# Twelve attention heads of the second block: the key's high half is copied later, and VectorE waits for all three copies of a head at once

## The chip, the cores and the metric

The kernel runs on one core of a Trainium2 chip. The metric is device time in microseconds (us) of one execution; lower is better. The core has TensorE (PE; its weight loads are shown apart as PEld), VectorE (DVE), ScalarE (ACT), GpSimd (POOL) and SyncE (SP), which run their own instruction streams and meet at semaphores.

## The reference, cut to what matters

Two transformer-like blocks of two layers each, run one after the other on 512 tokens of width 1024, all in float32. The change lies in the mixer of the second block:

```python
qa = _rope(qa.reshape(bsz, seq, A_Q_HEADS, HEAD_DIM), cos, sin)      # 8 query heads, 2 key heads
ka = _rope(ka.reshape(bsz, seq, A_KV_HEADS, HEAD_DIM), cos, sin)
oa, _ = _banded_attention(qa, ka, va, A_WINDOW, a_sink)
...
qb = _rope(qb.reshape(bsz, seq, B_HEADS, HEAD_DIM), cos, sin)        # 12 heads in 3 groups,
kb = _rope(kb.reshape(bsz, seq, B_HEADS, HEAD_DIM), cos, sin)        # each with a key of its own
for g, (window, dil) in enumerate(B_GROUPS):
    o, lse = _dilated_attention(qb[:, :, hs], kb[:, :, hs], vb[:, :, hs], window, dil)
...
s = jnp.einsum('nqkgd,nskd->nkgqs', qj.astype(jnp.float32) * scale, kj)
```

## The kernel before, in words

Every float32 product is made from rounded parts: `hi` is a value rounded to the narrower type fp32r, `lo` is the value less `hi`. A dense product is three matmuls (L546 to L548). The weights are streamed in units of 128x1024; GpSimd forms each unit's low half (L519) after TensorE has given a slot back (L514).

In the second block's attention the scores take two matmuls instead (L774, L775), since a head is only 64 wide and 128 rows are there. A *stack* tile holds the high half of a head in 64 rows and the same head's low half (query), or the high half again (key), in the other 64. For a query head `n` there is one tile, `stack[4 + n % 2]`. For the key there are two: one with the high half in both halves of the rows, one with the low half in both. ScalarE makes the high halves (a copy that rounds: L1901, L1931, L1935, semaphore `stack_hi`); VectorE makes the low halves by a subtraction (`stack_low`, L1519, semaphore `stack_lo`).

Heads 0 to 7 are those of `qa`; they share two keys that are stacked before the attention starts, so each needs one copy and one subtraction. Heads 8 to 19 are those of `qb`; each needs three copies (query; key in its own rows; key in the other rows) and three subtractions (query; key twice).

The attention runs as a software pipeline over 80 tasks, four query blocks (128 queries each) for each of the 20 heads, so head n has the tasks 4n to 4n+3. Each engine has its own loop over `it`:

- TensorE in iteration `it`: the scores of task it+1 (L774, L775) into one of three banks; a filler, one or two quarters of a dense tile (six matmuls a quarter, L546 to L548); the transposes of the probabilities of task it-2 (L785); probabilities times values of task it-3 (L793). The transposes of task i wait for the exponentials of i and for VectorE's output copy of i-3; the scores of task j wait for VectorE to have read the scores of j-3.
- VectorE in iteration `it`: reads the scores of task it and finds their maximum (L1164); copies out the output of task it-4 (L1181, L1183); then its side work: in some iterations a rotated tile (L1505, L1506, L1507, L1512), and in it = 4n-4 the query's `stack_low` of head n, in it = 4n-3 the key's.
- ScalarE in iteration `it`: the exponentials of task it (L1731), the stack copies, the copy of the transposed probabilities of task it-2 to SBUF (L1740, `pT`), and in some iterations the evacuation of a gate tile (L1914). At it = 4n-5 it makes the query's and the first key copy of head n, at it = 4n-4 the second key copy.

The head's scores can't start before all its parts stand: TensorE waits for both counters ahead of L774. In the code `other(r)` is the other 64 rows, and `head_2` names the parts and the count `need` that `stack_hi` has reached when all the copies of the head are made.

The order of each engine's work is fixed by these loops; rotated tiles fall in iterations 3, 7, 14, 18, 25, 29, 36, 40, 47, 51, 58 and 61, and gate tiles in 11, 21, 32, 43, 54, 65, 69, 72, 76 and 80. The whole attention runs twice, once a layer.

Of the kernel before, what the change touches and what calls it, by code (L numbers as in the profile page):

```python
# [25 lines left out]
ACT = mybir.ActivationFunctionType  # L26
# [19 lines left out]
A_QH, A_KVH, HD = 8, 2, 64  # L46
# [84 lines left out]
def build(nc, xt, weights, cols, k1, k2, relb, pos_row, pos_col, pt, out):  # L131
    ctx = ExitStack()
    with ctx:
# [191 lines left out]
        rope_done = sem("rope_done")  # L325
# [11 lines left out]
        stack_hi = sem("stack_hi")  # L337
# [91 lines left out]
        def head_2(l, n):  # L429

            if n < A_QH:
                return [(aq[n // 2], stack[4 + n % 2], None)], slice(64 * (n % 2), 64 * (n % 2) + 64), L + 17 * l + 5, 48 * l + 5 + n
            m = n - A_QH
            c, p = m // 2, m % 2
            return ([(bq[c], stack[4 + p], None), (bk[c], stack[2 * p], stack[2 * p + 1])], slice(64 * p, 64 * p + 64),
                    L + 17 * l + 5 + 2 * (c + 1), 48 * l + 15 + 3 * m)

        def other(r):
            return slice(64 - r.start, 128 - r.start)

        TASKS = {("1", l): tasks_1(1 - l % 2, l) for l in range(L)}
# [97 lines left out]
        def _(pe):  # L539
# [223 lines left out]
            def attention(l, ts, slots, fill):  # L763
                n = len(ts)
                for it in range(-1, n + 3):
                    if it + 1 < n:
                        t = ts[it + 1]
                        pe.wait_ge(stack_hi, t.more["stacked"])
                        pe.wait_ge(stack_lo, t.more["stacked"])
                        if q.s >= 3:  # L770
                            pe.wait_ge(s_free, q.s - 2)
                        lq, kh, kl = t.maps[0]
                        s_ap = ps[:, S_BANK[q.s % 3], 0:t.n]
                        nc.tensor.matmul(s_ap, lq, kh, start=True, stop=False)  # L774
                        nc.tensor.matmul(s_ap, lq, kl, start=False, stop=True).then_inc(s_done, 1)  # L775
                        q.s += 1
                    if it >= 0:
                        fill(it)
                    if 0 <= it - 2 < n:
                        i, t = it - 2, ts[it - 2]  # L780
                        pe.wait_ge(exp_done, t.s0 + 1)
                        if i >= 3:
                            pe.wait_ge(o2_ready, n * l + i - 2)
                        for kb in range(t.n // P):
                            last = nc.tensor.transpose(ps[:, TO_BANK[i % 3], kb * P:(kb + 1) * P],  # L785
                                                       slots(i)[0][i % 4][:, kb * P:(kb + 1) * P], ident)
                        last.then_inc(t_done, 1)
                        q.task += 1
                    if 0 <= it - 3 < n:
                        i, t = it - 3, ts[it - 3]  # L790
                        pe.wait_ge(pt_ready, t.id + 1)
                        for kb, v in enumerate(t.vs):
                            last = nc.tensor.matmul(ps[:, TO_BANK[i % 3], 0:64], slots(i)[1][t.id % 2][:, kb * P:(kb + 1) * P], v,  # L793
                                                    start=(kb == 0), stop=(kb == len(t.vs) - 1))
                        last.then_inc(pv_done, 1)
# [9 lines left out]
            for l in range(L):  # L805
                a, b = in_buf[l], 1 - in_buf[l]
                A, B = (hi[a], lo[a]), (hi[b], lo[b])
                need = q.chunk
# [69 lines left out]
                need = q.chunk  # L878
                q.chunk += NC_
                dense(8, A, NC_, need, (4, turn_last))  # L880
                need = q.chunk
# [53 lines left out]
            for l in range(L):  # L935
                need = q.chunk
# [8 lines left out]
                for tb in range(NTB):  # L945
                    if tb:
                        pe.wait_ge(md_turned, NTB * l + tb)
                    k = slice(32 * tb, 32 * tb + 32)
# [37 lines left out]
                need = q.chunk  # L986
# [3 lines left out]
                need = q.chunk  # L990
# [20 lines left out]
        def _(dve):  # L1011
# [486 lines left out]
            for l in range(L):  # L1498
# [15 lines left out]
                def stack_low(src, high, low, r, n_high):  # L1514

                    dve.wait_ge(stack_hi, n_high)
                    to = (low, low) if low is not None else (high,)
                    for dst, rows in zip(to, (other(r), r)):
                        V.tensor_tensor(dst[rows, :], src[r, :], high[r, :].bitcast(F32), ALU.subtract).then_inc(stack_lo, 1)  # L1519
# [3 lines left out]
                for kv in range(A_KVH):  # L1523
                    r = slice(64 * kv, 64 * kv + 64)
# [7 lines left out]
                def dilated(it):  # L1532

                    for k, kind in enumerate(FILL_KIND):
                        if FILL_END[k] + 1 == it and kind == "R":
                            j = FILL_KIND[:k].count("R")
                            rope_tile((bq, bk)[j % 2][j // 2], B_RES[j // 4])
                        elif FILL_END[k] + 1 == it:
                            q.tile += 1
                            q.unit += 1  # L1540
                    n = it // 4 + 1
                    if 2 <= n < A_QH + 12 and it % 4 in (0, 1):
                        parts, r, ropes, need = head_2(l, n)
                        if it % 4 < len(parts):
                            dve.wait_ge(rope_done, ropes)
                            stack_low(*parts[it % 4], r, need - len(parts) + it % 4 if len(parts) > 1 else need)

                attention(l, TASKS["2", l], slots_2, dilated)
                q.tile += N_CHAIN + N_COMBINE
                q.unit += N_CHAIN + N_COMBINE  # L1550
# [80 lines left out]
        def _(act):  # L1631
            q = Seq()
            A_ = nc.scalar.activation
# [83 lines left out]
                        A_(slots(i)[1][t.id % 2][:, 0:t.n], ps[:, TO_BANK[i % 3], 0:t.n], ACT.Copy).then_inc(pt_ready, 1)  # L1717
                    side(it)

            def attention(ts, slots, stacks, side):  # L1720
                n = len(ts)
                for it in range(n + 3):
                    if it < n:
                        t, s = ts[it], ts[it].s0
                        act.wait_ge(s_free, s + 1)
                        if t.kind == "sink":
                            q.sink += 1
                            act.wait_ge(ngm_ready, q.sink)
                            A_(esk(s), t.more["sink"], ACT.Exp, bias=ngm(s))
                        p_ap = slots(it)[0][it % 4][:, 0:t.n]  # L1730
                        A_(p_ap, p_ap, ACT.Exp, bias=t.more.get("m", ngm(s)), scale=-1.0,  # L1731
                           accum_out=t.more.get("d", rsum(s))).then_inc(exp_done, 1)
                        q.s += 1
                    stacks(it)
                    if 0 <= it - 2 < n:
                        i, t = it - 2, ts[it - 2]
                        act.wait_ge(t_done, t.id + 1)
                        if t.id >= 2:
                            act.wait_ge(pv_done, t.id - 1)
                        A_(slots(i)[1][t.id % 2][:, 0:t.n], ps[:, TO_BANK[i % 3], 0:t.n], ACT.Copy).then_inc(pt_ready, 1)  # L1740
                    side(it)
# [8 lines left out]
            for l in range(L):  # L1750
# [4 lines left out]
                if l == 0:  # L1755
                    for qb in range(NTB):
                        off, n = P * (qb * (qb + 1) // 2), P * (qb + 1)
# [135 lines left out]
            for l in range(L):  # L1893
# [4 lines left out]
                def stack_high(src, high, low, r):  # L1898

                    for rows in (r, other(r)) if low is not None else (r,):  # L1900
                        A_(high[rows, :], src[r, :], ACT.Copy).then_inc(stack_hi, 1)  # L1901
# [9 lines left out]
                def gate(j):  # L1911

                    tile_ready()
                    A_(gate_s[j][:, :], ps[:, BANK[q.tile], :], ACT.Identity,  # L1914
                       bias=pcol("b_gate", l, 8 * (j % 2) + j // 2)).then_inc(free(), 1)

                def gates(it):
                    for k, kind in enumerate(FILL_KIND):
                        if FILL_END[k] + 1 == it and kind == "G":
                            gate(FILL_KIND[:k].count("G"))  # L1920
                        elif FILL_END[k] + 1 == it:
                            q.tile += 1
                            q.unit += 1

                def stacks(it):
                    n = (it + 5) // 4
                    if it % 4 == 3 and n < A_QH + 12:
                        parts, r, ropes, _ = head_2(l, n)
                        act.wait_ge(rope_done, ropes)
                        for src, high, low in parts:  # L1930
                            A_(high[r, :], src[r, :], ACT.Copy).then_inc(stack_hi, 1)  # L1931
                    elif it % 4 == 0 and A_QH <= it // 4 + 1 < A_QH + 12:
                        parts, r, _, _ = head_2(l, it // 4 + 1)
                        src, high, _ = parts[1]
                        A_(high[other(r), :], src[r, :], ACT.Copy).then_inc(stack_hi, 1)  # L1935

                attention(TASKS["2", l], slots_2, stacks, gates)

                def turned_high(c):
                    act.wait_ge(o_turned, 6 * l + c + 1)  # L1940
# [220 lines left out]
```

## Time and profile before

| | |
|---|---|
| median of 3 runs | 3050.86 us (3050.35 to 3057.0) |
| profiled execution | 3057.0 us, its span 3055.3 us |
| mean granted TensorE clock | 0.981 |
| PE busy | 2970.9 us, 97% |
| DVE, ACT, POOL busy | 1318.7, 830.5, 1363.7 us |
| second block's attention, layer 0 / layer 1 | about 1438 to 1637 us / 2280 to 2477 us of the span |

The span is from the first to the last instruction. Busy is the time in which an engine had an instruction running. All times of rows are in us from the start of the span.

### The profile page before, as it was taken

How to read it: one execution, taken by the hardware profiler on the slowest of the kernel's cores; microseconds unless marked ns; L12 is line 12 of the kernel's file. 1: busy time of each engine (PE TensorE's matmuls, PEld its weight loads, DVE VectorE, ACT ScalarE, POOL GpSimd, SP SyncE). 2: the span in 40 equal slices, each digit the busy share in tenths (PEclk: the TensorE clock that was granted, in tenths of full speed). 3: DMA queues.
4: the chain of work that ended last, by engine and by line, in shares of the span. 5: the costliest groups of instructions: out<-in, count | busy, mean ns of one | idle time of the engine just before them, and what ended most of it. 6: DMA issues, size and time to landing. Idle time of an engine off the chain costs nothing.

```text
span 3055.3 us, 40868 instructions
## 1 busy us (share of the span) xinstructions
PE 2970.9 (97%) x14132; PEld 2429.4 (80%) x14132; DVE 1318.7 (43%) x3089; ACT 830.5 (27%) x1855; POOL 1363.7 (45%) x924
## 2 busy tenths in 40 slices
PE   8999999999999999999999999999999999999998
PEld 6777788887777788878888768888688888688885
DVE  4475434244483525244773531112347735311123
ACT  3354212122363312121553230001225532310012
POOL 4221555554222555555233645555353336355552
PEclk9898999999999999999999999999999999999999
DMA  7312555565323565555333645556453336455562
GB/s 249 101 63 85 186 195 193 195 201 178 97 84 108 180 193 193 193 197 186 104 125 120 211 155 194 194 183 203 138 186 111 118 118 216 156 193 193 186 200 89
DMA packets 136522, 494.18 MB, mean 162 GB/s; under 512 B 15280, under 2 KB 15536, under 8 KB 136112
## 3 DMA queue, kind: packets, MB, share of 16 engines
q0 software_dynamic: 66240, 241.20, 24.6%
q1 hardware_dynamic: 68544, 245.40, 24.2%
q10 hardware_dynamic: 1584, 5.46, 0.5%
q8 instruction: 104, 1.70, 0.2%
q14 instruction: 50, 0.41, 0.0%
HBM read 489.90 MB, written 2.10 MB: 161 GB/s over the span
## 4 chain that ended last, share of the span: by engine, by line
PE 93%; DVE 3%; ACT 1%; issue 1%; DMA 1%; POOL 0%; ACTq 0%; POOLq 0%; DVEq 0%
PE ps L546 25%; PE ps L547 25%; PE ps L548 25%; PE ps L724 3%; PE ps L747 2%; PE ps L793 2%; PE ps L673 1%; PE ps L737 1%; PE ps L675 1%; PE ps L674 1%; PE ps L785 1%; PE ps L931 1%; PE ps L774 1%; DMA w_hi<-weights 1%; PE ps L775 1%
## 5 line engine op out<-in xcount | busy, mean ns | idle before, releaser
L546 PE MATMUL ps<-hi,w_hi 128*128 128x512 f32 x3216 | 1272.9, 396 | 16.3 <-DVE lo L1078 8.8
L547 PE MATMUL ps<-hi,w_lo 128*128 128x512 f32 x3216 | 1259.7, 392 | 0.0
L548 PE MATMUL ps<-lo,w_hi 128*128 128x512 f32 x3216 | 1259.7, 392 | 0.0
L519 POOL TENSOR_TENSOR w_lo<-w_raw,w_hi 128x1024 fp32r<-128x1024 f32 x460 | 1107.0, 2407 | 136.7 <-DMA w_hi<-weights 127.0
L514 POOL DMA_DIRECT2D w_hi<-weights x460 | 261.1, 568 | 1510.3 <-PE ps L548 1380.6
L546 PEld LDWEIGHTS ps<-hi,w_hi 128*128 128x128 f32 x3216 | 608.6, 189 | 168.6 <-issue 34.7
L548 PEld LDWEIGHTS ps<-lo,w_hi 128*128 128x128 f32 x3216 | 607.9, 189 | 129.5
L547 PEld LDWEIGHTS ps<-hi,w_lo 128*128 128x128 f32 x3216 | 609.1, 189 | 118.4
L1858 ACT ACTIVATE ps<-hb,col 128x512 f32<-128x512 f32 x88 | 68.6, 782 | 381.2 <-DVE hb L1107 381.2
L1608 DVE SCALAR_TENSOR_TENSOR x<-x,ps 128x512 f32<-128x512 f32 x64 | 43.9, 688 | 287.1 <-PE ps L548 287.1
L1971 ACT ACTIVATE sq<-ps 128x512 f32<-128x512 f32 x64 | 38.2, 597 | 466.0 <-PE ps L548 466.0
L1260 DVE TENSOR_TENSOR x<-x,ps 128x512 f32<-128x512 f32 x64 | 43.8, 687 | 231.4 <-PE ps L548 231.4
L1107 DVE TENSOR_TENSOR hb<-ps,rx 128x512 f32<-128x512 f32 x88 | 60.1, 686 | 187.4 <-PE ps L548 174.4
L1602 DVE SCALAR_TENSOR_TENSOR ps<-ps,sq 128x512 f32<-128x512 f32 x64 | 44.7, 698 | 214.0 <-ACT sq L1971 148.0
L1038 DVE TENSOR_TENSOR lo<-ps,hi 128x512 fp32r<-128x512 f32 x108 | 74.7, 691 | 76.3 <-ACT hi L1641 76.3
L1164 DVE CUSTOM_DVE_ANT_0 pr<-ps,kc 128x128 f32<-128x128 f32 (+2 forms) x160 | 64.9, 405 | 66.8 <-PE ps L775 63.9
L1731 ACT ACTIVATE pr<-pr,small 128x128 f32<-128x128 f32 (+2 forms) x160 | 78.6, 491 | 43.7 <-DVE small L1164 43.2
L673 PE MATMUL ps<-w_hi,hi 128*128 128x384 f32 (+2 forms) x256 | 87.3, 341 | 2.7 <-issue 1.4
L1641 ACT ACTIVATE hi<-ps 128x512 fp32r<-128x512 f32 x108 | 64.7, 599 | 88.2 <-DVE ps L1602 54.7
L793 PE MATMUL ps<-v,pT 128*128 128x64 f32 x608 | 85.7, 262 | 0.8 <-ACT pT L1740 0.6
L675 PE MATMUL ps<-w_hi,lo 128*128 128x384 f32 (+2 forms) x256 | 86.4, 337 | 0.0
L674 PE MATMUL ps<-w_lo,hi 128*128 128x384 f32 (+2 forms) x256 | 86.3, 337 | 0.0
(329 smaller groups left out, 3230.1 us busy)
## 6 DMA issues: line engine op xcount, KB each, us to landing
w_raw<-weights SPq DMA_DIRECT2D x460, 512.0 KB, 3.5
w_hi<-weights POOLq DMA_DIRECT2D x460, 512.0 KB, 3.8
x<-xt SPq DMA_DIRECT2D x8, 256.0 KB, 10.2
out<-x SPq DMA_DIRECT2D x8, 256.0 KB, 2.1
kc<-k ACTq DMA_DIRECT2D x1, 1345.5 KB, 5.8
bias<-relb ACTq DMA_DIRECT2D x2, 512.0 KB, 5.1
bias<-relb ACTq DMA_DIRECT2D x1, 1024.0 KB, 4.8
praw<-pt ACTq DMA_DIRECT2D x2, 512.0 KB, 3.4
```

Of the source, the lines that this page charges most:

```text
L514: pool.dma_start(whi[s][:, :], weights[i * RING + s]).then_inc(w_hi_in[s], 16)
L519: nc.gpsimd.tensor_tensor(wlo[s][:, :], raw[s][:, :], whi[s][:, :].bitcast(F32), ALU.subtract).then_inc(w_split, 1)
L546: nc.tensor.matmul(out_ap, w[0], xx[0], start=first, stop=False)
L547: nc.tensor.matmul(out_ap, w[1], xx[0], start=False, stop=False)
L548: return nc.tensor.matmul(out_ap, w[0], xx[1], start=False, stop=last)
L673: nc.tensor.matmul(o, xh, whi[slot][:, w], start=(u == 0 and k == 0), stop=False)
L674: nc.tensor.matmul(o, xh, wlo[slot][:, w], start=False, stop=False)
L675: last = nc.tensor.matmul(o, xl, whi[slot][:, w], start=False, stop=(u == n_units - 1 and k == per - 1))
L724: nc.tensor.matmul(ps[:, S_BANK[q.s % 3], 0:t.n], lq, rk, start=True, stop=True).then_inc(s_done, 1)
L793: last = nc.tensor.matmul(ps[:, TO_BANK[i % 3], 0:64], slots(i)[1][t.id % 2][:, kb * P:(kb + 1) * P], v, start=(kb == 0), stop=(kb == len( ...
L1038: V.tensor_tensor(dst[1][:, i, :], src, dst[0][:, i, :].bitcast(F32), ALU.subtract).then_inc(lo_ready, 1)
L1731: A_(p_ap, p_ap, ACT.Exp, bias=t.more.get("m", ngm(s)), scale=-1.0, accum_out=t.more.get("d", rsum(s))).then_inc(exp_done, 1)
```

## The change

Four edits, all in the second block's attention:

1. TensorE's wait for `stack_hi` ahead of each task's scores is dropped (80 a layer); that for `stack_lo` stays.
2. VectorE's `stack_low` of each of the two parts of a head waits until `stack_hi` has reached `need`, the count after all three copies, where before the query's waited for the first copy and the key's for the second. For heads with one part nothing changes in the count.
3. ScalarE's copies move from between the exponentials and `pT` to the end of the iteration, behind `pT` and the gate tile.
4. At it = 4n-5 ScalarE now copies the query alone; both key copies are made at it = 4n-4.

```diff
-                        pe.wait_ge(stack_hi, t.more["stacked"])
                         pe.wait_ge(stack_lo, t.more["stacked"])
...
                         if it % 4 < len(parts):
                             dve.wait_ge(rope_done, ropes)
-                            stack_low(*parts[it % 4], r, need - len(parts) + it % 4 if len(parts) > 1 else need)
+                            stack_low(*parts[it % 4], r, need)
...
-            def attention(ts, slots, stacks, side):
+            def attention(ts, slots, side):
...
                         q.s += 1
-                    stacks(it)
                     if 0 <= it - 2 < n:
                         i, t = it - 2, ts[it - 2]
...
-                def stacks(it):
                     n = (it + 5) // 4
-                    if it % 4 == 3 and n < A_QH + 12:
-                        parts, r, ropes, _ = head_2(l, n)
-                        act.wait_ge(rope_done, ropes)
-                        for src, high, low in parts:
-                            A_(high[r, :], src[r, :], ACT.Copy).then_inc(stack_hi, 1)
-                    elif it % 4 == 0 and A_QH <= it // 4 + 1 < A_QH + 12:
-                        parts, r, _, _ = head_2(l, it // 4 + 1)
-                        src, high, _ = parts[1]
-                        A_(high[other(r), :], src[r, :], ACT.Copy).then_inc(stack_hi, 1)
+                    if 2 <= n < A_QH + 12 and it % 4 in (3, 0):
+                        parts, r, ropes, _ = head_2(l, n) if it % 4 == 3 else head_2(l, it // 4 + 1)
+                        k = (it + 1) % 4
+                        if k < len(parts):
+                            act.wait_ge(rope_done, ropes)
+                            stack_high(*parts[k], r)
```

`stack_high` is there before: it copies to the rows `r`, and for a key also to the other rows.

## Rows read from the trace of the kernel before

**Rows 1.** Waits of TensorE in 1438:1680 (total, times, longest)
```profile
PE ps L793 <- ACT pT L1740: 0.3, 1, 0.3
```

**Rows 2.** Timeline, head 8 (start, duration, engine, line)
```profile
1511.40 0.61 ACT L1931 ACTIVATE stack<-bq 64x512 fp32r<-64x512 f32 x1
...
1511.92 0.61 ACT L1931 ACTIVATE stack<-bk 64x512 fp32r<-64x512 f32 x1
...
1512.84 0.69 DVE L1519 TENSOR_TENSOR stack<-bq,stack 64x512 fp32r<-64x512 f32 x1
...
1514.64 0.49 ACT L1740 ACTIVATE pT<-ps 128x384 f32<-128x384 f32 x1 [0.39 <-PE ps L785]
...
1515.26 0.28 DVE L1181 TENSOR_SCALAR aq<-ps,small 128x64 f32<-128x64 f32 x1 [0.57 <-PE ps L793]
...
1515.50 2.42 POOL L519 TENSOR_TENSOR w_lo<-w_raw,w_hi 128x1024 fp32r<-128x1024 f32 x1
...
1518.91 1.40 DVE L1519 TENSOR_TENSOR stack<-bk,stack 64x512 fp32r<-64x512 f32 x2
...
1521.30 0.36 PE L774 MATMUL ps<-stack,stack 128*128 128x256 f32 x1
```

**Rows 3.** Timeline, head 9
```profile
1526.62 0.69 ACT L1914 ACTIVATE sq<-ps,kc 128x512 f32<-128x512 f32 x1
...
1526.95 3.77 DVE L1519 TENSOR_TENSOR stack<-bk,stack 64x512 fp32r<-64x512 f32 x2
1527.05 2.39 POOL L519 TENSOR_TENSOR w_lo<-w_raw,w_hi 128x1024 fp32r<-128x1024 f32 x1
...
1531.32 0.36 PE L774 MATMUL ps<-stack,stack 128*128 128x256 f32 x1
```

**Rows 4.** Timeline, head 12
```profile
1557.46 0.49 ACT L1740 ACTIVATE pT<-ps 128x384 f32<-128x384 f32 x1 [0.30 <-PE ps L785]
...
1562.76 0.31 PE L774 MATMUL ps<-stack,stack 128*128 128x128 f32 x1
```

**Rows 5.** Timeline, head 14
```profile
1577.49 0.40 ACT L1731 ACTIVATE pr<-pr,small 128x128 f32<-128x128 f32 x1 [1.44 <-DVE small L1164]
...
1577.52 0.33 PE L793 MATMUL ps<-v,pT 128*128 128x64 f32 x2
...
1577.66 0.31 PE L774 MATMUL ps<-stack,stack 128*128 128x128 f32 x1
...
1577.80 0.27 PE L775 MATMUL ps<-stack,stack 128*128 128x128 f32 x1
...
1580.74 2.40 POOL L519 TENSOR_TENSOR w_lo<-w_raw,w_hi 128x1024 fp32r<-128x1024 f32 x1
...
1581.54 0.31 PE L774 MATMUL ps<-stack,stack 128*128 128x128 f32 x1
```

**Rows 6.** Timeline, head 16
```profile
1594.80 0.28 ACT L1740 ACTIVATE pT<-ps 128x128 f32<-128x128 f32 x1
...
1595.73 2.40 POOL L519 TENSOR_TENSOR w_lo<-w_raw,w_hi 128x1024 fp32r<-128x1024 f32 x1
...
1600.57 0.30 PE L774 MATMUL ps<-stack,stack 128*128 128x128 f32 x1 [1.91 <-issue]
```

**Rows 7.** Timeline, first tasks of layer 0
```profile
1438.57 0.36 PE L774 MATMUL ps<-stack,stack 128*128 128x256 f32 x1 [2.57 <-ACT v L1699]
...
1439.31 0.63 PE L546 MATMUL ps<-hi,w_hi 128*128 128x512 f32 x1
...
1443.58 0.33 PE L774 MATMUL ps<-stack,stack 128*128 128x384 f32 x1
```

**Rows 8.** Timeline, first tasks of layer 1
```profile
2280.45 0.36 PE L774 MATMUL ps<-stack,stack 128*128 128x256 f32 x1 [2.57 <-ACT v L1699]
...
2281.11 0.39 PE L546 MATMUL ps<-hi,w_hi 128*128 128x512 f32 x1
...
2283.88 0.33 PE L774 MATMUL ps<-stack,stack 128*128 128x384 f32 x1
```

More of the change, by code:

```diff
@@ L1923, in gates @@
                             q.unit += 1
-                def stacks(it):
                     n = (it + 5) // 4
-                    if it % 4 == 3 and n < A_QH + 12:
-                        parts, r, ropes, _ = head_2(l, n)
-                        act.wait_ge(rope_done, ropes)
-                        for src, high, low in parts:
-                            A_(high[r, :], src[r, :], ACT.Copy).then_inc(stack_hi, 1)
-                    elif it % 4 == 0 and A_QH <= it // 4 + 1 < A_QH + 12:
-                        parts, r, _, _ = head_2(l, it // 4 + 1)
-                        src, high, _ = parts[1]
-                        A_(high[other(r), :], src[r, :], ACT.Copy).then_inc(stack_hi, 1)
-                attention(TASKS["2", l], slots_2, stacks, gates)
+                    if 2 <= n < A_QH + 12 and it % 4 in (3, 0):
[4 more added lines that the diff above has]
+                            stack_high(*parts[k], r)
+                attention(TASKS["2", l], slots_2, gates)
                 def turned_high(c):
```

## The prediction

> **What bounds the kernel now.** I read the table of the page first: PE is busy 97% of the span, every other engine under half. So an edit can lengthen the kernel only where it makes TensorE idle, and can shorten it only where TensorE idles now. The waits of TensorE, restricted to the second block's attention, come next. Apart from the first task, TensorE lost 0.3 us to a late `pT` at the stage's end [rows 1] and 1.91 us ahead of the first scores of head 16 [rows 6]; layer 1 shows the same two. The profile calls the second one "issue", but the semaphore behind it is `stack_lo`: VectorE's last subtraction for head 16 ends just before. What is to be seen: TensorE is the bound, but at a head's first task it may be held by VectorE. I therefore laid out, from the timeline, for each of heads 8 to 19 four times: when `pT` of it = 4n-4 ended on ScalarE, when the key's `stack_low` ended, when GpSimd's L519 ran, and when the head's scores started.
>
> **Edit 1, the dropped wait.** The counter on `stack_hi` was always full long before that on `stack_lo`, so it never bound. As an instruction it costs nothing visible: two 64-column matmuls L793 are followed by L774, which has the waits ahead, after 0.14 us, and one 128-column L774 by L775, with no wait ahead, after 0.14 us too [rows 5]. I take 0. Bound for a gain: the resolution of these rows, 0.02 us for 160 dropped waits, 3 us. Bound for a loss: 0.
>
> **Edit 3, the place of the copies.** `pT` no longer stands behind one or two copies. TensorE waited for a `pT` only at the stage's end, where no copy stands ahead [rows 1], so this gains 0. For heads 2 to 7 the one copy comes 0.3 to 0.7 us later; VectorE takes it up an iteration later and TensorE four iterations later: 0.
>
> **Edits 2 and 4, the cost.** For heads 8 to 19, VectorE at it = 4n-4 now can't start the query's `stack_low` before ScalarE has finished both key copies, which stand behind `pT` of task 4n-6 (and a gate tile at 32 and 72). That `pT` waits for TensorE's transposes, so it can't come earlier. Two copies in a row take 1.13 us (1511.40 to 1512.53) [rows 2]. Queued behind the waiting `stack_low` on VectorE are the maximum of task 4n-3, an output copy, the rotated tile if there is one (29 and 61), and the key's two subtractions, for which TensorE waits.
>
> *Head 8.* `pT` ends at 1515.13, the copies at 1516.26. GpSimd's L519 runs from 1515.50 to 1517.92 [rows 2], and a subtraction beside it does not advance: the key's pair for head 9, begun 0.1 us before an L519, took 3.77 us instead of 1.40 and ended 1.28 us after it [rows 2, 3], that is, one subtraction of 0.6 and one of 0.7 after the release. So the query's ends at about 1518.5, where before it ended at 1513.53. From there to the end of the output copy VectorE needs 1.44 us (1513.53 to 1515.54 less 0.57 idle), and then 4.77 us for rotated tile and key's pair (to 1520.31) [rows 2]: 1524.7. TensorE would have started head 8 at 1521.30 [rows 2]: 3.4 us late. Without the L519 it would be 1516.26 + 0.69 + 1.44 + 4.77 = 1523.2: 1.9 late.
>
> The Trainium skill, "GPSIMD Engine Reference", section Key points, says that GpSimd shares its SBUF interfaces with VectorE, with contention for VectorE instructions that have two SBUF inputs. The rows agree (3.77 us beside L519, 1.40 alone); by this rule the sum for head 8 is the larger one.
>
> *Head 9.* `pT` ends at 1526.60, the gate takes 0.69, the copies end at 1528.4, inside the L519 that ends at 1529.44; query 1530.05, maximum and output copy 0.8 (an estimate: the 1.44 of head 8 less what only a task with a sink needs), key's pair 1.40: 1532.3 against 1531.32 [rows 3]: 1.0. In layer 1 this L519 comes a little earlier, and 0.2 is left; I keep 1.0 as the larger end.
>
> *Heads 10 to 13: covered.* For head 12: `pT` ends 1557.95, copies 1559.1, query 1559.8, then 0.8 and 1.40: 1562.0, with TensorE due at 1562.76 [rows 4]: 0, with 0.7 to spare. Head 10's query already waits behind a rotated tile, and heads 11 and 13 have more room.
>
> *Head 14.* The exponentials (1577.49, about 0.5 with the read of the sum), `pT` 0.3, copies 1.13: 1579.4; query 1580.1; maximum and output copy of the now shorter tasks 0.55 (estimated down from the 0.8); the key's pair would start at 1580.7, together with the L519 from 1580.74 to 1583.14, and end 1.28 after it: 1584.4, against 1581.54 [rows 5]: 2.9. Without L519 1582.1: 0.6. *Head 15*, by the same sum, has the second subtraction caught: 2.2 (0.3 without).
>
> *Head 16.* `pT` ends 1595.08, copies 1596.2, inside the L519 to 1598.13; query 1598.7; maximum and output copy 0.5; 4.77: 1604.0, against 1600.57 [rows 6]: 3.4. Without: 1596.2 + 0.69 + 0.5 + 4.77 = 1602.2: 1.6. TensorE now idles there already, so all of it shows. *Heads 17 and 18* have the query's subtraction caught in an L519: 1.9 and 0.9 (0 without). *Head 19* has a gate ahead and no L519: 1.0 either way.
>
> After each stall TensorE is later by that amount, and GpSimd's L519, which follows TensorE's release of a slot, with it; so the next head's sum holds in the shifted frame, and the stalls add.
>
> Sum of a layer: 3.4 + 1.0 + 2.9 + 2.2 + 3.4 + 1.9 + 0.9 + 1.0 = 16.7 us; two layers 33.4. Without any L519 effect: 1.9 + 0 + 0.6 + 0.3 + 1.6 + 0 + 0 + 1.0 = 5.4, two layers 10.8.
>
> **The clock.** TensorE sat idle 2.57 us ahead of the first task in both layers. In layer 0 the dense matmuls after it took 0.63 us, at the lower clock of 1.2 GHz, and the third task began 5.01 us after the first [rows 7]; in layer 1 they took 0.39 us and it began 3.43 us after [rows 8]. So such a gap costs 1.6 us in one of two cases. The forecast makes three of that size a layer (heads 8, 14, 16): 3 x 2 x 1.6 / 2 = 5 us. Bounds: 0, and 16 us if every gap over 2 us (five a layer at most) pays it.
>
> **Total.** 33.4 + 5 = 38 us. Against the profiled execution, 3057.0 us, that is 3095; this execution lies 6.1 us above the median of the runs, which I take as the base: 3050.9 + 38 = 3089. The parts of the sum that depend on an L519 hitting within 0.3 us (heads 14, 15 and 9) make me take slightly less, 3087.
>
> **Rivals.**
> - *The order alone costs, GpSimd does not add.* The waits slide so that subtractions miss the L519s. Against it: they are 2.4 us long and TensorE sets both. Price: +10.8, 3062; anything up to 3070 counts here.
> - *Covered everywhere.* VectorE is busy 43% and heads 10 to 13 show room enough; if the key copies came earlier than I think, all would be like these: no change, 3051. Against it: head 16 has no room at all now [rows 6].
> - *Faster.* The dropped wait is worth its 0.02 us at 160 places and the late `pT` vanishes: -3.6, 3047. It decides only if the query's wait costs nothing at heads 8 and 16; the queue behind it speaks against.
> - *Stalls breed.* The late output copies also hold the transposes of the same iterations, and each gap lowers the clock: 33.4 + 16 plus some 1 us at four heads, 3104 and more. For: at it = 62 the transposes come within 1 us of it.
> - *The change does not do what it says*: if the count `need` were reached at the first copy, nothing would wait. By the code it is reached at the third.
>
> **How the numbers follow.** Chances: forecast (3070 to 3102) 0.71, order alone 0.14, covered 0.06, faster 0.03, more than 3102 0.06. The range 3060 to 3103 takes the first two and their bounds. A measurement of this kernel tells 0.2% (6 us) from no change; by the cases: faster 0.03, same 0.06, slower 0.91.
>
> **What would show it.** Right: in the changed profile VectorE's query `stack_low` idles on ScalarE's key copies (about 24 times, 1.5 to 3.5 us each); gaps of about 3 us ahead of L774 at heads 8, 14 and 16 and about 2 at 15 and 17; none at 10 to 13; nothing changed outside the two attention stages but the clock. The attention of layer 0 grows by 17 to 20 us. Wrong: if subtractions and L519 no longer meet, or ScalarE reaches the key copies before the transposes that I hold it to.

## The result, and the profile after

| | before | after |
|---|---|---|
| median of 4 runs | 3053.93 us (3050.35 to 3060.85) | 3108.62 us (3099.79 to 3115.08) |
| ratio, 95% interval | | 1.0166 (1.0139 to 1.0194) |
| profiled execution, its span | 3057.0, 3055.3 us | 3108.27, 3106.6 us |
| mean granted TensorE clock | 0.981 | 0.974 |
| first to last scores of the attention, layer 0 / 1 | 192.8 / 191.3 us | 221.2 / 216.2 us |

The change costs 55 us of the medians; thirteen executions of the changed kernel lie between 3089.5 and 3115.1 us. The forecast was 3087 us with a range up to 3103, so the kernel is slower, as forecast, but by 22 us more. The two attention stages account for the whole growth of the span: 28.4 + 24.9 = 53.3 us of 51.3. (After the change one line fewer stands ahead of each name: L774 is now L773, L1519 is L1518, L785 is L784; the copies to `stack` are L1899.)

I read the waits of TensorE in the stage first, as before [rows 1]. This is the profile after, 1438 to 1672 us: total, times, longest.

```profile
PE ps L773 <- DVE stack L1518: 13.1, 7, 3.5
PE ps L773 <- ACT v L1698: 2.5, 1, 2.5
PE ps L784 <- DVE bq L1182: 1.8, 2, 0.9
PE ps L792 <- ACT pT L1738: 1.1, 5, 0.3
```

Where TensorE lost 1.9 us once ahead of a head's first scores, it now loses 13.1 us at seven, each time to a subtraction (an eighth, head 9, shows as small delays of the transposes and 0.3 us of idle time for `pT`). Next, all executions of L1518: durations (min/median/max), and what it sat idle for.

```profile
L1518 DVE TENSOR_TENSOR stack<-bk,stack x48: 682/686/3075, 1522.7 to 2516.7; 64x512 fp32r<-64x512 f32 x48
L1518 DVE TENSOR_TENSOR stack<-bq,stack x24: 684/687/2499, 1516.3 to 2514.8; 64x512 fp32r<-64x512 f32 x24
...
  ACT stack L1899: 81.4, 32
```

The subtraction takes 0.69 us, up to 3.08 beside something else, and VectorE idled 81 us in front of it, over the span, until a copy of ScalarE's ended. In the kernel before it idled for the copies 4.1 us:

```profile
  ACT stack L1901: 2.8, 2
  ACT stack L1931: 1.3, 2
```

The standstill itself, up to 3.1 us, is there before as well. Head 8 of layer 0 shows the whole chain; the rows answer to [rows 2]. Timeline: start, duration, engine, line.

```profile
1514.49 0.49 ACT L1738 ACTIVATE pT<-ps 128x384 f32<-128x384 f32 x1 [0.83 <-PE ps L784]
...
1514.88 1.27 ACT L1899 ACTIVATE stack<-bk 64x512 fp32r<-64x512 f32 x2
...
1515.36 2.40 POOL L519 TENSOR_TENSOR w_lo<-w_raw,w_hi 128x1024 fp32r<-128x1024 f32 x1
...
1516.25 2.06 DVE L1518 TENSOR_TENSOR stack<-bq,stack 64x512 fp32r<-64x512 f32 x1 [3.60 <-ACT stack L1899]
...
1521.68 1.04 DVE L1511 TENSOR_TENSOR bk<-tmp,tmp 128x512 f32<-128x512 f32 x1
...
1522.74 1.40 DVE L1518 TENSOR_TENSOR stack<-bk,stack 64x512 fp32r<-64x512 f32 x2
...
1524.20 0.58 PE L773 MATMUL ps<-stack,stack 128*128 128x256 f32 x1 [2.86 <-DVE stack L1518]
...
1524.79 0.63 PE L546 MATMUL ps<-hi,w_hi 128*128 128x512 f32 x1
```

The query's subtraction starts when the second key copy ends (1516.15). It runs into the L519 that began at 1515.36 and ends 0.55 us after it, at 1518.31; the forecast said 1518.5. The output copy, the rotated tile and the key's pair follow in order, and TensorE starts at 1524.20, 2.86 us idle. The last row is a dense matmul after the gap: 0.63 us, the lower of the clock's two levels (1.2 GHz), where it took 0.39 before [rows 8].

Head 14 is caught in another way: the query's subtraction goes free, the key's first one is hit.

```profile
1584.83 0.68 DVE L1518 TENSOR_TENSOR stack<-bq,stack 64x512 fp32r<-64x512 f32 x1 [1.83 <-ACT stack L1899]
...
1586.01 3.06 DVE L1518 TENSOR_TENSOR stack<-bk,stack 64x512 fp32r<-64x512 f32 x1
1586.14 2.37 POOL L519 TENSOR_TENSOR w_lo<-w_raw,w_hi 128x1024 fp32r<-128x1024 f32 x1
...
1589.84 0.48 PE L773 MATMUL ps<-stack,stack 128*128 128x128 f32 x1 [2.71 <-DVE stack L1518]
```

Head 16, beside [rows 6]:

```profile
1611.68 1.27 ACT L1899 ACTIVATE stack<-bk 64x512 fp32r<-64x512 f32 x2
...
1612.60 2.39 POOL L519 TENSOR_TENSOR w_lo<-w_raw,w_hi 128x1024 fp32r<-128x1024 f32 x1
...
1613.06 2.48 DVE L1518 TENSOR_TENSOR stack<-bq,stack 64x512 fp32r<-64x512 f32 x1 [5.59 <-ACT stack L1899]
...
1616.15 0.30 PE L784 MATMUL ps<-kc,pr 128*128 128x128 f32 x1 [0.90 <-DVE bq L1182]
...
1619.08 1.40 DVE L1518 TENSOR_TENSOR stack<-bk,stack 64x512 fp32r<-64x512 f32 x2
...
1620.53 0.47 PE L773 MATMUL ps<-stack,stack 128*128 128x128 f32 x1 [3.48 <-DVE stack L1518]
```

Here the output copy is late too, so the transposes (L784) idle 0.9 us before the scores idle 3.5. Last, the busy time and the granted clock (the figure before the last two: PEclk) in stretches of the stage, after the change:

```profile
core 0: us, PE busy (x) PEld busy (x) DVE busy (x) ACT busy (x) POOL busy (x), PEclk, DMA share, GB/s
1438.00:1521.00 83.00, 82.62 (x485) 72.01 (x485) 58.61 (x210) 42.69 (x131) 25.31 (x17) 0.98 0.34 114
1521.00:1584.00 63.00, 59.83 (x352) 51.50 (x351) 42.39 (x117) 33.08 (x90) 17.86 (x12) 0.97 0.31 101
1584.00:1640.00 56.00, 44.50 (x184) 35.69 (x184) 28.91 (x70) 19.44 (x64) 12.44 (x10) 0.79 0.23 76
```

and heads 14 to 16 before the change:

```profile
1576.00:1615.00 39.00, 36.98 (x207) 30.94 (x206) 29.77 (x81) 21.44 (x71) 13.75 (x10) 1.00 0.40 126
```

TensorE stood idle for 11.5 of those 56 us. The clock of 0.79 says that TensorE also ran part of its work at half speed, which was not so before. The question for the experiments is how much each of the two is worth, and what carries the stall.

### The profile page after: what moved, and what is told of

It reads as the page before. It is cut to its first block, busy times and chain, and to the rows that moved or that the text cites. A ratio compares the mean times of both kernels' runs of the same rounds, so it can differ in the third digit from the quotient of the medians.

```text
span 3106.6 us, 40866 instructions
## 1 busy us (share of the span) xinstructions
PE 2996.1 (96%) x14132; PEld 2447.6 (79%) x14132; DVE 1318.1 (42%) x3089; ACT 830.3 (27%) x1855; POOL 1363.8 (44%) x924
## 3 DMA queue, kind: packets, MB, share of 16 engines
q10 hardware_dynamic: 1584, 5.46, 0.5%
## 4 chain that ended last, share of the span: by engine, by line
PE 90%; DVE 4%; issue 3%; ACT 2%; DMA 1%; POOL 0%; ACTq 0%; DVEq 0%; POOLq 0%
PE ps L546 24%; PE ps L547 24%; PE ps L548 24%; PE ps L724 3%; PE ps L747 2%; PE ps L792 2%; PE ps L673 1%; PE ps L675 1%; PE ps L674 1%; PE ps L737 1%; PE ps L784 1%; PE ps L930 1%; PE ps L773 1%; PE ps L774 1%; DMA w_hi<-weights 1%
## 5 line engine op out<-in xcount | busy, mean ns | idle before, releaser
L546 PE MATMUL ps<-hi,w_hi 128*128 128x512 f32 x3216 | 1279.6, 398 | 16.4 <-DVE lo L1077 5.3
L519 POOL TENSOR_TENSOR w_lo<-w_raw,w_hi 128x1024 fp32r<-128x1024 f32 x460 | 1106.8, 2406 | 139.5 <-DMA w_hi<-weights 130.3
L792 PEld LDWEIGHTS ps<-v,pT 128*128 128x128 f32 x608 | 81.8, 194 | 10.2 <-ACT pT L1738 4.7
L773 PE MATMUL ps<-stack,stack 128*128 128x128 f32 (+2 forms) x160 | 59.1, 370 | 31.1 <-DVE stack L1518 26.2
## 6 DMA issues: line engine op xcount, KB each, us to landing
x<-xt SPq DMA_DIRECT2D x8, 256.0 KB, 10.2
```

What stands on the lines that cost most here:

```text
L519: nc.gpsimd.tensor_tensor(wlo[s][:, :], raw[s][:, :], whi[s][:, :].bitcast(F32), ALU.subtract).then_inc(w_split, 1)
L546: nc.tensor.matmul(out_ap, w[0], xx[0], start=first, stop=False)
```

## The experiments

Each ratio is to the kernel before on the same chip (medians of 3052.1 to 3054.3 us). A kernel's edit is against the changed kernel unless it says "before".

### 1 to 3: which of the edits costs

The first kernel keeps all edits but one: the query's subtraction waits for its own copy again.

```diff
-                            stack_low(*parts[it % 4], r, need)
+                            stack_low(*parts[it % 4], r, need - 2 if len(parts) > 1 and it % 4 == 0 else need)
```

> The changed kernel, but the query's subtraction waits for the first copy of its head alone, as in the kernel before; the key's two still wait for all three. Theory A (the whole cost comes from the query's subtraction that stands at the head of VectorE's queue until the key copies are made): the gaps ahead of the first scores of heads 8, 14 and 15 vanish, the one at head 16 is back at 1.9 us, and the time is 3052 to 3058 us. Theory B (the key copies' place behind pT costs by itself, since the key's subtractions get them late): gaps of about 1 us stay at heads 14 to 17 and the time is above 3065.

Measured: 3056.5 us against 3052.12, ratio 1.0010 (0.9999 to 1.0021). The waits of TensorE in the stage are down to

```profile
PE ps L773 <- DVE stack L1518: 2.7, 2, 1.9
```

The gap of 1.9 us at head 16 is back, and one of 0.8 us at head 17, which the expectation did not have, is new; the stages are 1.0 and 0.9 us longer than before. So the dropped wait on `stack_hi`, the copies' new place, and the query copied alone are together worth nothing that can be told from no change in the whole time; they were not measured one by one. The loss is in the query's wait for the key's copies.

The second adds only that wait to the kernel before, whose copies stand ahead of `pT` and whose first key copy is made an iteration earlier.

```diff
-                            stack_low(*parts[it % 4], r, need - len(parts) + it % 4 if len(parts) > 1 else need)
+                            stack_low(*parts[it % 4], r, need)
```

> The kernel before with one edit alone: both subtractions of a head wait for all three copies; the copies stay where they were, two at it = 4n-5 and the third at it = 4n-4, ahead of pT. Theory A (the wait costs by how late the third copy is, and here it is only 0.6 to 1.6 us later than the query's subtraction wants it): 3056 to 3064 us, a gap at head 14 of about 2 us and nothing at head 8. Theory B (the count alone is the cost wherever the copies stand): 3090 or more.

Measured: 3062.82, ratio 1.0037 (1.0025 to 1.0050), as by theory A. Two gaps in layer 0, at heads 14 and 16 (in layer 1 they are 2.0 and 2.3 us, with 0.9 at head 17):

```profile
1579.95 0.30 PE L774 MATMUL ps<-stack,stack 128*128 128x128 f32 x1 [2.03 <-issue]
...
1600.62 0.30 PE L774 MATMUL ps<-stack,stack 128*128 128x128 f32 x1 [1.95 <-issue]
```

The third is the changed kernel with the copies back between the exponentials and `pT`; both key copies are still made at it = 4n-4.

```diff
+                    stacks(it)
                     if 0 <= it - 2 < n:
                         i, t = it - 2, ts[it - 2]
```

> The changed kernel with the copies put back between the exponentials and pT (still one copy at it = 4n-5, two at it = 4n-4, and the full count). The two key copies then need not wait for TensorE's transposes. Theory A (the wait for the transposes behind which the copies stand is what makes them late): 3056 to 3066 us. Theory B (two copies in it = 4n-4 instead of one is enough): 3085 or more.

Measured: 3066.66, ratio 1.0048 (1.0032 to 1.0064), at the upper end of theory A; gaps of 2.5 (head 14), 1.9 (16) and 0.8 us (17) in layer 0. The same wait costs 11 us with one key copy left at 4n-4, 15 us with two of them ahead of `pT`, and 55 us with two behind it. The place of the copies is worth nothing alone (first kernel) and 40 us together with the wait: only with the wait does ScalarE's order reach the key's pair.

### 4 and 5: what the clock is worth

To tell the stall from the clock that falls after it, unused matmuls were put into TensorE's gaps of layer 0 and 1, ahead of the wait for the stack.

```diff
+        GAP_FILL = {32: 6, 56: 6, 60: 6, 64: 7}
...
-                        pe.wait_ge(stack_lo, t.more["stacked"])
                         if q.s >= 3:
                             pe.wait_ge(s_free, q.s - 2)
+                        for _ in range(GAP_FILL.get(it + 1, 0)):
+                            nc.tensor.matmul(ps[:, S_BANK[q.s % 3], :], ident, kc2[:, K2["cos"]:K2["cos"] + S], start=True, stop=True)
+                        pe.wait_ge(stack_lo, t.more["stacked"])
```

> The changed kernel with matmuls added that nobody uses: 6, 6, 6 and 7 of 128x512 ahead of the wait for stack_lo at the first task of heads 8, 14, 15 and 16 in each layer, written to the score bank that the scores then overwrite. They are 0.46 us each by the four of the kernel before's L800, so they fit in the gaps of 2.7 to 3.5 us. Theory A (about half of the loss is TensorE's lower clock after the gaps, not the gaps): the dense matmuls after heads 8, 14, 15, 16 take 0.39 us instead of 0.63, and the time falls by 15 to 24 us to 3080 to 3095. Theory B (the slow stretches cost little, the gaps carry the loss): 3100 to 3115.

Measured: 3107.24, ratio 1.0180 (1.0160 to 1.0199). This says nothing on the price of the clock, since the matmuls overran the gaps: the six of head 8 are shown as twelve and take 5.37 us where the gap was 2.86.

```profile
1521.37 5.37 PE L772 MATMUL ps<-kc,kc 128*128 128x512 f32 x12
1526.18 0.68 PE L776 MATMUL ps<-stack,stack 128*128 128x256 f32 x1
```

It does show that they hold the clock: 0.97 in 1584 to 1640, where it was 0.79. So the next kernel has half of them, 3, 3, 3 and 4.

```diff
-        GAP_FILL = {32: 6, 56: 6, 60: 6, 64: 7}
+        GAP_FILL = {32: 3, 56: 3, 60: 3, 64: 4}
```

> As the kernel with filled gaps, with 3, 3, 3 and 4 matmuls, since each of them turned out to be shown as two and to take 0.9 us: 2.7 us at heads 8, 14 and 15 and 3.6 us at head 16, as long as the gaps of the changed kernel. Theory A (about half of the loss is TensorE's lower clock after the gaps): the dense matmuls of heads 14 to 17 take 0.39 us, the first scores of each head start no later than in the changed kernel, and the time is 3082 to 3095. Theory B (the gaps carry the loss): 3100 to 3115.

Measured: 3085.9, ratio 1.0108 (1.0071 to 1.0144). Windows of this kernel in layer 0:

```profile
1521.00:1584.00 63.00, 62.40 (x369) 53.10 (x368) 42.67 (x119) 34.31 (x94) 19.94 (x14) 1.00 0.34 104
1584.00:1640.00 56.00, 52.26 (x251) 38.27 (x250) 33.72 (x87) 24.82 (x79) 15.69 (x11) 1.00 0.34 110
```

The stalls are still there, only filled, and the clock is at 1.00 in both. Layer 1 is not quite as clean: behind head 17, whose gap has no added matmuls, the clock fell once, from 2474 to 2478 us, and that cost 1.6 us. The attention stages take 210.0 and 209.3 us, 17.2 and 18.0 more than before, where the changed kernel takes 28.4 and 24.9 more. So the stalls are worth 17.2 + 16.4 = 33.6 us and the clock 11.2 + 8.5 = 19.7 us by the stages. By the medians the added matmuls give back 22.7 us (3108.62 less 3085.9, each on its own chip).

How late the scores of each head start in layer 0, step by step (us; "clock" is what was lost at the lower clock behind the head's gap, in the changed kernel; this reading is direct, and 0.5 us above the difference to the kernel with the clock held):

| head | 8 | 9 | 10 to 13 | 14 | 15 | 16 | 17 | 18 | 19 | sum |
|---|---|---|---|---|---|---|---|---|---|---|
| forecast | 3.4 | 1.0 | 0 | 2.9 | 2.2 | 3.4 | 1.9 | 0.9 | 1.0 | 16.7 |
| clock held | 3.1 | 1.1 | 0 | 2.9 | 2.9 | 3.2 | 2.0 | 0.9 | 1.2 | 17.2 |
| changed kernel, stall | 3.1 | 0.9 | 0 | 2.9 | 2.9 | 3.1 | 1.9 | 0.8 | 1.1 | 16.7 |
| changed kernel, clock | 1.6 | 0 | 0 | 2.8 | 2.9 | 2.8 | 1.6 | 0 | 0 | 11.7 |

In layer 1 of the changed kernel the same five gaps were followed by the lower clock. Against the kernel with the clock held it cost 1.3 us behind head 8, 1.5 behind 14, 1.6 behind 15, 2.6 behind 16 and 1.5 behind 17; head 9 was late by 0.3 us there.

### 6 and 7: what GpSimd's L519 adds

L519 was cut to 16 of its 1024 columns, once in the changed kernel and once in the kernel before.

```diff
-                nc.gpsimd.tensor_tensor(wlo[s][:, :], raw[s][:, :], whi[s][:, :].bitcast(F32),
+                nc.gpsimd.tensor_tensor(wlo[s][:, 0:16], raw[s][:, 0:16], whi[s][:, 0:16].bitcast(F32),
```

> The changed kernel with GpSimd's L519 cut from 1024 to 16 columns; the rest of the weights' low half stays at a zero written at the start, so it is left out of the products. Read against the same cut in the kernel before. Theory A (VectorE's subtractions stand still beside L519, and that carries over half of the gaps and, through them, of the slow clock): the gaps ahead of heads 8 and 16 are about 1.9 and 2.5 us, those ahead of 14 and 15 under 0.7, those of 17 and 18 vanish, and the difference to the kernel before with the same cut is 8 to 20 us. Theory B (the order of the waits alone makes the gaps): gaps as in the changed kernel and a difference of 40 us or more.

> The kernel before with the same cut of L519 to 16 columns (the weights' low half is left out of the products). Theory A: TensorE bounds it as before; the gap ahead of head 16 falls from 1.9 us to about 1, since the rotated tile's last step no longer stands still; 3044 to 3054 us. Theory B (GpSimd's L519 paces the whole kernel): below 3040.

Measured: 3051.43 (changed) and 3035.64 (before, same edit), ratios to the unedited kernel before 0.9997 (0.9983 to 1.0011) and 0.9944 (0.9927 to 0.9960). The change costs 15.8 us where L519 is short, 55 us where it takes 2.4. No subtraction of the cut changed kernel takes over 0.70 us, so none stands still:

```profile
L1522 DVE TENSOR_TENSOR stack<-bk,stack x48: 682/685/690, 1502.1 to 2458.5; 64x512 fp32r<-64x512 f32 x48
```

The gaps of layer 0 are 1.5 us at head 8 (1.9 was expected), 0.3 at 14, 15 and 17 (none was expected at 17), 0.45 at 19, and one large one, at head 16, after which the clock fell again:

```profile
1585.71 0.33 PE L777 MATMUL ps<-stack,stack 128*128 128x128 f32 x1 [3.19 <-DVE stack L1522]
...
1587.01 0.63 PE L550 MATMUL ps<-hi,w_hi 128*128 128x512 f32 x1
```

The stages are 7.1 and 6.9 us longer. Both figures are 1.6 us too low for what heads 8 to 19 lose, since the cut kernel before ran its first tasks at the lower clock in both layers and the cut changed kernel in neither: from head 7 on it is 8.7 and 8.5 us. Less some 1.6 us for the lower clock after head 16, about 7 us a layer are waits, where the forecast's sum without any L519 effect was 5.4.

The kernel before fell to 3035.64, by 18.6 us and not by at most 10. That number lies in the range of theory B. But GpSimd did not pace the kernel: in the unedited kernel before TensorE waits for L519 only 1.5 us in all. 11 us of the 18 by which the span shrank are idle time of TensorE. The largest part of what it waited for VectorE outside the attention is this, in the kernel before,

```profile
L1078 DVE SCALAR_TENSOR_TENSOR lo<-x,col,hi x32: 736/739/2891, 10.7 to 1001.3; 128x512 fp32r<-128x512 f32 x32
...
  PE ps L546: 8.8, 5
```

that is, the low half of the scaled input of the first block's products, another VectorE instruction with both tiles in SBUF. In the cut kernel none of the 32 takes over 0.75 us and TensorE doesn't wait for them, though it waits 6.3 us for L519's own unit instead. The other 7 us are busy time of TensorE (2970.9 to 2963.7 us); the granted clock is 0.983 instead of 0.981.

### 8: the queue order

In the kernel before, VectorE's subtractions go ahead of the rotated tile of the same iteration, so that the key's pair no longer has it in front.

```diff
                 def dilated(it):
+                    n = it // 4 + 1
+                    if 2 <= n < A_QH + 12 and it % 4 in (0, 1):
...
                     for k, kind in enumerate(FILL_KIND):
```

> The kernel before with VectorE's subtractions ahead of the rotated tile in the same iteration (they come together at it = 29, 36, 40 and 61). Theory A (the one gap inside the attention, 1.9 us ahead of head 16, is the key's subtractions standing behind the rotated tile): it vanishes in both layers, 3046 to 3052 us, 2 to 4 us below the kernel before. Theory B (the rotated tile then comes late and holds the fill bank or a later head): same or slower, 3052 to 3060.

Measured: 3061.94, ratio 1.0031 (1.0016 to 1.0047): no gain but a loss, a little above theory B's range. The earlier pair now meets L519, at two places in layer 0. VectorE's and GpSimd's rows there:

```profile
1507.64 3.60 DVE L1519 TENSOR_TENSOR stack<-bk,stack 64x512 fp32r<-64x512 f32 x2
...
1507.57 2.40 POOL L519 TENSOR_TENSOR w_lo<-w_raw,w_hi 128x1024 fp32r<-128x1024 f32 x1
...
1589.78 3.60 DVE L1519 TENSOR_TENSOR stack<-bk,stack 64x512 fp32r<-64x512 f32 x2
...
1590.43 2.39 POOL L519 TENSOR_TENSOR w_lo<-w_raw,w_hi 128x1024 fp32r<-128x1024 f32 x1
```

and the rotated tile behind it is late for what waits on it; the gap has moved to the transposes of head 16's neighbourhood.

```profile
1596.84 0.30 PE L785 MATMUL ps<-kc,pr 128*128 128x128 f32 x1 [1.51 <-DVE bq L1183]
```

The lower clock followed it, in both layers (0.50 in 1598 to 1601 us).

### 9 and 10: do the stalls add

Each kernel gives the query its early count back for one half of the heads; the other half keeps the full count.

```diff
-                            stack_low(*parts[it % 4], r, need)
+                            stack_low(*parts[it % 4], r, need - 2 if len(parts) > 1 and it % 4 == 0 and n >= 14 else need)
```

> The changed kernel with the query's early count given back to heads 14 to 19, so that only heads 8 to 13 have the long wait. Theory A (the clock falls cost most where gaps follow each other closely): a gap of 2.9 us at head 8 and of 0.3 at head 9 in each layer, one slow stretch behind each of 1.7 us, no gap at 14 and 15: 3060 to 3066 us. Theory B (each gap costs the same, with its clock): a sixth to a fifth of the 54 us, that is 3062 to 3065, and the other part 3095 to 3100; the two theories part in the next kernel and in the slow stretches that the profile shows.

Measured: 3067.74, ratio 1.0053 (1.0036 to 1.0071), 2 to 3 us above both theories: besides the stretch behind head 8, the clock fell behind head 16's gap of 1.9 us too. The second has `n < 14`.

> The changed kernel with the query's early count given back to heads 8 to 13, so that only heads 14 to 19 have the long wait. The gaps there are 2.7, 2.7, 4.4 (less the 1.9 of before), 1.4, 0.4 and 0.4 us, 10 in all a layer, 20 in both. Theory A (TensorE's clock stays low from head 14 to 17): 20 of gaps and 17 to 24 of clock, 3090 to 3100 us. Theory B (the clock falls once in two gaps of 2.6 us and costs 1.6 us, as forecast): 20 and 4 to 8, 3076 to 3082.

Measured: 3088.29, ratio 1.0117 (1.0083 to 1.0152), between the two theories. Its waits of TensorE in layer 0:

```profile
PE ps L773 <- DVE stack L1518: 10.2, 6, 3.5
PE ps L784 <- DVE bq L1182: 1.8, 2, 0.9
```

0.53% and 1.17% make 1.70%, where the whole change costs 1.66%, so within the intervals the two parts add. The waits do so exactly, with the 2.9 us of head 8: 2.9 + 10.2 = 13.1. The clock does not quite: the stages of the two kernels are 48.2 us longer together, against 53.3. With heads 14 to 19 alone the clock stayed up behind head 15, after the same 2.71 us of idle time, and behind head 17, in both layers.

### 11 and 12: the rotated tile in front of head 16

The last rotated tile of the stage stands in it = 61, in front of the key's pair of head 16. In both kernels it moves one iteration later.

```diff
-                        if FILL_END[k] + 1 == it and kind == "R":
+                        if FILL_END[k] + 1 + (k == 16) == it and kind == "R":
```

> The kernel before with the last rotated tile (it = 61) made one iteration later (it = 62), so that it no longer stands ahead of the key's subtractions of head 16. Theory A (the gap of 1.9 us ahead of head 16 is that queue on VectorE): it is gone in both layers and nothing else moves, 3.8 us less, 3046 to 3052 us, a ratio of about 0.9988. Theory B (the tile's 4 us of VectorE work hold TensorE wherever they stand at this point, as when the subtractions were put first): no gain or a loss.

Measured: 3055.5, ratio 1.0008 (0.9996 to 1.0021). The gap of 1.91 us [rows 6] is gone, and a new one stands where it does as much harm: the tile now delays a maximum, and TensorE waits for `pT`.

```profile
1598.41 0.43 PE L793 MATMUL ps<-v,pT 128*128 128x64 f32 x2 [1.46 <-ACT pT L1740]
```

The lower clock followed this gap of 1.5 us too (0.50 in 1600 to 1603 us), in both layers.

> The changed kernel with the same shift of the last rotated tile. Theory A (what TensorE pays for the long wait is the sum of what is queued behind the waiting subtraction on VectorE, and at head 16 the tile is 3 to 4 us of it): the gap of 3.5 us ahead of head 16 falls below 1 us, with its slow stretch; 3093 to 3102 us. Theory B (the gap at head 16 is set by the subtraction's end beside L519 alone): 3104 to 3112.

Measured: 3090.46, ratio 1.0120 (1.0098 to 1.0142), the 3.48 us ahead of head 16 gone. In the changed kernel the same move gives back 18 us by the medians (3108.62 less 3090.46, each on its own chip) and 14 by the stages, where 7 to 16 had been expected: what stands queued behind the waiting subtraction is part of the price.

## Why the prediction was off, step by step

- **The waits: right.** 16.7 us a layer was forecast; with the clock held 17.2 us were measured in layer 0 and 16.4 in layer 1 (18.0 less the 1.6 of the one fall of the clock). The eight heads that are late are the ones named, heads 10 to 13 are covered, and the query's subtraction ends within 0.2 us of the time worked out for head 8. VectorE's idle time ahead of the query's subtraction was longer than named: 1.6 to 5.6 us, at 22 of the 24 places, where 1.5 to 3.5 was said.
- **Single heads: two sizes off.** Head 15 lost 2.9 us, not 2.2: the first key subtraction was caught in L519, not the second. At heads 8 and 16 it was 3.1 instead of 3.4: the 4.77 us for rotated tile and key's pair, read at head 8 before the change, held 0.3 us in which the tile's last step stood beside L519 (1.32 us), and after the change it runs free (1.04 us). These cancel, and that the total came within 0.2 us is in part luck.
- **L519 more than doubles the loss: right in kind.** With it 55 us, without 15.8; the waits alone 33.6 us, against about 14 without it, where the forecast had 33.4 and 10.8. The rule that went with it holds as to the standstill. The Trainium skill, "SBUF — State Buffer", section Terms, says that the two engines take the shared ports by a lock for a whole instruction, and that the loser blocks fully; the trace agrees as to the blocking (3.06 us: L519's 2.37 and 0.56 more after it). In the Trainium skill, "SBUF — State Buffer", the section "SBUF: two separate sides" adds that whoever starts first has the lock; by the records this was not so at head 14, where the subtraction began 0.13 us ahead of L519 and still stood, while L519 kept its 2.37 us.
- **The dropped wait and the place of the copies, at 0: right as a sum.** 1.0010 (0.9999 to 1.0021) for all of them together; no run has one of them alone.
- **The clock: the step that failed.** The term was 3 gaps a layer, each paying 1.6 us in one of two cases: 5 us. Measured: 20 us by the stages, up to 23 by the medians. In both layers all five stalls paid (8, 14, 15, 16, 17), none was spared; in layer 0 three of them paid 2.8 to 2.9 us and not 1.6, in layer 1 one paid 2.6. So the attention of layer 0 grew by 28.4 us, where the forecast had named 17 to 20 as its sign. Both numbers came from the first tasks alone [rows 7, 8], where one of two paid, and paid 1.6. How long the low clock lasts is read from the dense matmuls after the gap; this is head 16, whose scores started at 1620.53:

```profile
1621.98 0.63 PE L548 MATMUL ps<-lo,w_hi 128*128 128x512 f32 x1
1622.41 0.63 PE L546 MATMUL ps<-hi,w_hi 128*128 128x512 f32 x1
...
1626.04 0.63 PE L546 MATMUL ps<-hi,w_hi 128*128 128x512 f32 x1
1626.46 0.45 PE L547 MATMUL ps<-hi,w_lo 128*128 128x512 f32 x1
1626.75 0.39 PE L548 MATMUL ps<-lo,w_hi 128*128 128x512 f32 x1
```

  About 6 us, to 1626.5, in which matmuls start 0.43 us apart and not 0.23: 6.0 x (1 - 0.23 / 0.43) = 2.8 us lost. At heads 14 and 15 it was as long, at 8 and 17 about 4 us (1524.20 to some 1528.2). The size of the gap doesn't tell which: 2.71 us ahead of head 14, 2.86 ahead of head 8, and the same 2.71 ahead of head 14 in layer 1 was followed by only some 3 us of low clock (1.5 us lost). Nor did it take one long gap: ahead of head 17 the idle time came in pieces, none over 0.93 us, and both layers paid there.
- **The rest.** Of the 21.6 us between 3087 and 3108.6, 15 are the clock by the stages (20 less 5), 3 the kernel before (3053.9 in this comparison, where the forecast started from 3050.9), 0.2 the waits (33.6 less 33.4), and 2 what the forecast had taken off by judgement. That leaves 1 to 2.
- **The rivals.** "Stalls breed" had the right sum, 33.4 + 16 and some: its bound of 16 us for the clock, every gap paying 1.6, was nearest to the measured 20, which is higher because four gaps paid more than 1.6; and the late output copies do hold the transposes (1.8 us a layer), though inside the forecast's waits. It got 0.06. The range stopped at 3103, short of this bound plus the shift of the base. "The order alone" (3062, which is 10.8 more) is what the kernel without L519 shows, in kind (15.8 more). "Covered" and "faster" fell at head 8.

Open is why a gap of 1.9 us ahead of head 16 left the clock up in the kernel before and in the first experiment, while smaller ones of 1.5 us were followed by the lower clock in experiments 8 and 11, and that of 1.9 us at head 16 was with heads 8 to 13 alone. With heads 14 to 19 alone even 2.7 us ahead of head 15 left it up. When only the count was changed, 2.0 us ahead of head 14 were followed by 0.63 us matmuls in layer 0 and left the clock up in layer 1. The runs show both and not what decides.

## What to carry to other kernels

A wait for "everything" on a strictly ordered engine is paid by all that stands behind the waiting instruction: cost it by the latest producer, by the queue behind it, and by what it then collides with. Where TensorE is dense, add to each new stall of about 2 us or more the low clock after it (here 1.3 to 2.9 us, and at times after 1.5 us of stall), and take the case in which every stall pays as likely, not as the edge: here all ten did, though in a kernel with half of the stalls some were spared. Filling a stall with unused matmuls tells the two apart, as long as they don't overrun it.

## What the runs showed of the hardware that I had not expected

- The low clock after stalls cost over a third of the whole loss (20 of 53 us), and 13 unused matmuls a layer took it away (in layer 0 clock 0.97 and 0.79 to 1.00 and 1.00), but for one fall in layer 1.
- A VectorE subtraction with both inputs in SBUF stands beside GpSimd's L519 even where its record begins 0.13 us earlier, and L519 is not lengthened (2.37 us).
- Cutting L519 to 16 columns in the kernel before saved 18.6 us in all, though TensorE has only 1.9 us of idle time behind VectorE in each attention stage of that kernel [rows 6]. Part of the rest is the same standstill elsewhere: VectorE's low half of the first block's input (L1078, 0.74 us, up to 2.89) is never over 0.75 us when L519 is short.
- A matmul of 128x512 on plain float32 operands is shown as two records and takes 0.9 us (5.37 us for six) where a dense one of rounded operands takes 0.23 us start to start.
